# Whole f32 keys for the later blocks, and a carry in hi and lo, in a stick-breaking attention

**Profiler page.** How to read it: one execution, slowest core, us unless ns; L and a number is a source line. 1 busy time by engine, 2 the same in 40 slices (tenths; PEclk the granted TensorE clock), 3 DMA queues, 4 the chain that set the end, 5 groups by cost and what they waited for, 6 DMA issues and landing times.

```text
span 282.8 us, 3857 instructions; the slowest of 8 cores (280.0 to 282.8 us)
## 1 busy us (share of the span) xinstructions
PE 273.5 (97%) x1424; PEld 228.6 (81%) x1424; DVE 178.8 (63%) x243; ACT 175.8 (62%) x250; POOL 30.8 (11%) x48
## 2 busy tenths in 40 slices
PE   8899999999999999999999999999999999999991
PEld 3688888689999999998878875678888888888880
DVE  3468316176821332246766956799899987978973
ACT  3475777565121452337465775668998696887852
POOL 5000000010013223322111230000000000000000
PEclk9999999999999979999999999999999999999997
DMA  6999989379602200024400189999999999999501
GB/s 164 278 314 315 322 279 317 123 218 279 248 0 74 76 0 2 0 74 159 141 0 2 46 249 345 330 355 342 316 359 341 344 341 341 316 331 340 213 0 74
DMA packets 17074, 59.18 MB, mean 209 GB/s; under 512 B 2320, under 2 KB 2448, under 8 KB 17056
## 3 DMA queue, kind: packets, MB, share of 16 engines
q1 hardware_dynamic: 17056, 58.94, 63.2%
HBM read 58.41 MB, written 0.52 MB: 208 GB/s over the span
## 4 chain that ended last, share of the span: by engine, by line
PE 91%; DMA 3%; DVE 2%; ACT 2%; issue 0%; ACTq 0%; DVEq 0%
PE psum L1096 19%; PE psum L1258 16%; PE psum L1235 16%; PE psum L997 14%; PE psum L1125 5%; PE psum L1163 4%; PE psum L1091 3%; PE psum L1139 3%; PE psum L1150 3%; PE psum L1181 2%; DMA x_raw<-xt 2%; PE psum L1045 2%; PE psum L1029 1%; DMA head<-head 1%; PE psum L1246 1%; PE psum L1092 1%
## 5 line engine op out<-in xcount | busy, mean ns | idle before, releaser
L721 DVE TENSOR_TENSOR rc_lo<-raw,rc_hi 128x1024 fp32r<-128x1024 f32 x49 | 57.0, 1219 | 7.7 <-ACT rc_hi L531 7.7
L721 DVE TENSOR_TENSOR rb_lo<-raw,rb_hi 128x1024 fp32r<-128x1024 f32 x39 | 46.6, 1220 | 19.7 <-ACT rb_hi L531 19.3
L1096 PE MATMUL psum<-xt_hl,rb_hi 128*128 128x352 f32 (+2 forms) x224 | 52.4, 320 | 0.3 <-DVE kf L798 0.3
L531 ACT ACTIVATE rc_hi<-raw 128x1024 fp32r<-128x1024 f32 x49 | 48.3, 1048 | 0.2 <-DMA raw<-w_all 0.2
L531 ACT ACTIVATE rb_hi<-raw 128x1024 fp32r<-128x1024 f32 x39 | 39.9, 1051 | 11.7 <-PE psum L1096 9.5
L1096 PEld LDWEIGHTS psum<-xt_hl,rb_hi 128*128 128x128 f32 x224 | 38.4, 191 | 0.5 <-issue 0.4
L997 PE MATMUL psum<-wv_hi,xt_hl 128*128 128x512 f32 x112 | 35.1, 393 | 0.9 <-DVE xt_hl L738 0.9
L1096 PE MATMUL psum<-xt_hl,rb_lo 128*128 128x352 f32 (+2 forms) x112 | 35.5, 317 | 0.0
L997 PEld LDWEIGHTS psum<-wv_hi,xt_hl 128*128 128x128 f32 x112 | 21.1, 188 | 6.0 <-issue 1.3
L997 PE MATMUL psum<-wv_lo,xt_hl 128*128 128x512 f32 x56 | 21.9, 392 | 0.0
L1096 PEld LDWEIGHTS psum<-xt_hl,rb_lo 128*128 128x128 f32 x112 | 21.3, 190 | 0.0
(11 more groups left out here) (190 smaller groups left out, 524.2 us busy)
## 6 DMA issues: line engine op xcount, KB each, us to landing
raw<-w_all SPq DMA_DIRECT2D x91, 512.0 KB, 11.6
row<-x_rows SPq DMA_DIRECT2D x9, 512.0 KB, 6.4
x_raw<-xt SPq DMA_DIRECT2D x7, 520.0 KB, 11.1
x_tok<-x_rows SPq DMA_DIRECT2D x1, 512.0 KB, 4.9
g_final_b<-g_final SPq DMA_DIRECT2D x1, 512.0 KB, 11.1
out<-o_buf SPq DMA_DIRECT2D x2, 256.0 KB, 2.2
head<-head SPq DMA_DIRECT2D x1, 396.0 KB, 3.7
x_raw<-xt SPq DMA_DIRECT2D x1, 256.0 KB, 5.0
```

The source lines that it names most:

```text
L531: nc.scalar.activation(parts(n)[0], raw[raw_slot(n)][:], ACT.Copy).then_inc(hi_done, 1)
L721: nc.vector.tensor_tensor(lo, raw[raw_slot(n)][:], hi.bitcast(F32), ALU.subtract).then_inc(lo_done, 1)
L1096: ins = nc.tensor.matmul(dst, w, x, start=(k == 0 and i == 0), stop=(k == KT - 1 and i == len(passes) - 1))
```

**Old kernel.**

| | before |
|---|---|
| time, median of 3 runs | 286.62 us (283.55 to 286.96) |
| the profiled execution's own time | 284.52 us |
| its span, first to last instruction | 282.8 us |
| TensorE matmul (PE) busy | 273.5 us, 97% |
| TensorE weight load (PEld) busy | 228.6 us, 81% |
| VectorE (DVE) busy | 178.8 us, 63% |
| ScalarE (ACT) busy | 175.8 us, 62% |
| GpSimd (POOL) busy | 30.8 us, 11% |
| chain that ended last | PE 91%, DMA 3%, DVE 2%, ACT 2% |

**Computes.**

```python
z = jnp.einsum("bhqd,bhkd->bhqk", qb, kb) * scale
mask = jnp.arange(end)[None, :] < jnp.arange(start, end)[:, None]
log_keep = jnp.where(mask, jax.nn.log_sigmoid(-z), 0.0)
between = lax.cumsum(log_keep, axis=3, reverse=True) - log_keep
a = jnp.where(mask, jnp.exp(jax.nn.log_sigmoid(z) + between), 0.0)
outs.append(jnp.einsum("bhqk,bhkd->bhqd", a, v[:, :, :end].astype(jnp.float32)))
```

**Modification.** The first 400 key columns (meta tokens and blocks 0 to 2) stay in hi and lo. The keys of blocks 3 to 7 are written once, in f32, straight out of PSUM into `k_tail`, and their logits are one f32 matmul with `q_tail`, an f32 copy of the queries, for each pair. The cuts of a key unit go from 352, 352 and 336 columns to 400, 320 and 320; only the first is split. In the first group VectorE splits the carry into `l_hi` and `l_lo`, and the carry's matmul becomes two in fp32r. `later` has one pair of buffers for both groups, zeroed again by GpSimd before the second.

```diff
+WHOLE_KEYS = 3
+K_SPLIT = N_META + P * WHOLE_KEYS
+Q_WHOLE = PW - 2 * OWN * WHOLE_KEYS
...
-    K_CUTS = [(0, 352), (352, 352), (704, 336)]
+    K_CUTS = [(0, K_SPLIT), (K_SPLIT, 320), (K_SPLIT + 320, 320)]
...
+    def halved(u):
+        return UNITS[u][0] == "k" and UNITS[u][2] == 0
+
     def k_rank(u):
-        return sum(UNITS[i][0] == "k" for i in range(u))
+        return sum(halved(i) for i in range(u))
...
                     if i == 0:
-                        pool.wait_ge(later_zero, 1)
+                        if t == NT:
+                            pool.wait_ge(s_ready, NT)
+                            nc.gpsimd.memset(later[:], 0.0).then_inc(later_zero, 1)
+                        pool.wait_ge(later_zero, g + 1)
                         pool.wait_ge(sp_made, t + 1)
                         if n:
                             pool.wait_ge(later_added, g * (NT - 1) + n)
                             pool.wait_ge(s_ready, t)
+                            pool.wait_ge(l_lo_made, min(t, NT) - 1)
...
             def queries_hi():
...
+                    nc.scalar.activation(q_tail[r, :, :].rearrange("p a (b t) -> p a b t", t=2 * OWN)[..., j * OWN:(j + 1) * OWN],
+                                         psum[r, 4, :].rearrange("p (a b t) -> p a b t", a=PAIRS, b=NB)[:, :, WHOLE_KEYS:, :],
+                                         ACT.Copy, scale=HD ** -0.5).then_inc(q_tail_made, 1)
...
                 dve.wait_ge(proj_ready, u + 1)
-                if k_rank(u) >= 2:
-                    dve.wait_ge(k_lo_made, k_rank(u) - 1)
-                nc.vector.tensor_tensor(kf[:, k_rank(u) % 2, 0:w], psum[:, u % 2, 0:w], r_row[:, c0:c0 + w],
-                                        ALU.mult).then_inc(proj_free, 1)
+                if halved(u):
+                    if k_rank(u) >= 2:
+                        dve.wait_ge(k_lo_made, k_rank(u) - 1)
+                    dst = kf[:, k_rank(u) % 2, 0:w]
+                else:
+                    dst = k_tail[p][:, c0 - K_SPLIT:c0 - K_SPLIT + w]
+                nc.vector.tensor_tensor(dst, psum[:, u % 2, 0:w], r_row[:, c0:c0 + w], ALU.mult).then_inc(proj_free, 1)
...
                 nc.vector.tensor_tensor(s_parts[1], v, s_parts[0].bitcast(F32), ALU.subtract).then_inc(sp_split, 1)
+                if t:
+                    o = 2 * OWN * (TILES[t][0] + 1)
+                    sums = later[:, t % 2, :, o:PW]
+                    dve.wait_ge(later_added, t)
+                    dve.wait_ge(s_ready, t)
+                    nc.vector.tensor_copy(l_hi[:, :, o:PW], sums).then_inc(l_hi_made, 1)
+                    dve.wait_ge(l_hi_made, t)
+                    nc.vector.tensor_tensor(l_lo[:, :, o:PW], sums, l_hi[:, :, o:PW].bitcast(F32), ALU.subtract).then_inc(l_lo_made, 1)
...
             def logits(t):
...
+                        if b >= WHOLE_KEYS:
+                            ks = slice(keys(b).start - K_SPLIT, keys(b).stop - K_SPLIT)
+                            ins = nc.tensor.matmul(z, k_tail[p][:, ks], q_tail[:, p, Q_WHOLE - width(b):], start=False, stop=True,
+                                                   skip_group_check=True)
+                            continue
...
                 if t % NT:
-                    pe.wait_ge(later_added, t // NT * (NT - 1) + t % NT)
                     n = PW - 2 * OWN * (blocks[0] + 1)
-                    ins = nc.tensor.matmul(both(z, t, blocks[0])[:, :, width(blocks[0]) - n:], neg_one[:, 0:m].bitcast(F32),
-                                           later[:, t // NT, t % NT % 2, :, PW - n:], start=False, stop=True,
-                                           skip_group_check=True)
+                    if t < NT:
+                        pe.wait_ge(l_lo_made, t)
+                        ones_of, sums_of = neg_one[:, 0:m], (l_hi, l_lo)
+                    else:
+                        pe.wait_ge(later_added, t - 1)
+                        ones_of, sums_of = neg_one[:, 0:m].bitcast(F32), (later[:, t % NT % 2],)
+                    for s in sums_of:
+                        ins = nc.tensor.matmul(both(z, t, blocks[0])[:, :, width(blocks[0]) - n:], ones_of, s[:, :, PW - n:],
+                                               start=False, stop=True, skip_group_check=True)
```

More of the change, by code:

```diff
@@ L99, in trunk @@
     RB = region(LP * 4)
-    KF = region(2 * 352 * 4)
+    KF = region(2 * K_SPLIT * 4)
     RING = region(3 * 2 * CW * 4)
@@ L122, in trunk @@
     diag_lo = at("diag_lo", [P, LP], F32R, KR + 4096 + LP * 4)
-    k_hl = [at(f"k_hl{p}", [P, 2, LP], F32R, KR + p * 2 * LP * 4) for p in range(PAIRS)]
+    k_hl = [at(f"k_hl{p}", [P, 2, K_SPLIT], F32R, KR + p * KHALF) for p in range(PAIRS)]
+    k_tail = [at(f"k_tail{p}", [P, LP - K_SPLIT], F32, KR + p * KHALF + 2 * K_SPLIT * 4) for p in range(PAIRS)]
+    Q_AT_END = KR + 3 * KHALF + 2 * K_SPLIT * 4 + (LP - K_SPLIT) * 4
+    q_tail = at("q_tail", [P, PAIRS, Q_WHOLE], F32, Q_AT_END)
     q_hi = at("q_hi", [P, PAIRS, PW], F32R, QR)
@@ L128, in trunk @@
     x_tok = at("x_tok", [P, D], F32, RB)
-    kf = at("kf", [P, 2, 352], F32, KF)
+    kf = at("kf", [P, 2, K_SPLIT], F32, KF)
     ones = at("ones", [P, P], F32, KF)
@@ L140, in trunk @@
     a_buf = at("a_buf", [P, 2, BANK], F32, o + 16384)
-    later = at("later", [P, 2, 2, 2, PW], F32, o + 20480)
+    later = at("later", [P, 2, 2, PW], F32, o + 20480)
+    l_hi = at("l_hi", [P, 2, PW], F32R, o + 24576)
+    l_lo = at("l_lo", [P, 2, PW], F32R, o + 26624)
     ht_hi = at("ht_hi", [P, KT, P], F32R, o)
@@ L357, in trunk @@
         v_ready, v_saved = sem("v_ready"), sem("v_saved")
-        q_part, q_saved, q_turned, q_hi_made, q_lo_made = (
-            sem("q_part"), sem("q_saved"), sem("q_turned"), sem("q_hi_made"), sem("q_lo_made"))
+        q_part, q_saved, q_turned, q_hi_made, q_lo_made, q_tail_made = (
+            sem("q_part"), sem("q_saved"), sem("q_turned"), sem("q_hi_made"), sem("q_lo_made"), sem("q_tail_made"))
         proj_ready, proj_free, k_hi_made, k_lo_made = sem("proj_ready"), sem("proj_free"), sem("k_hi_made"), sem("k_lo_made")
@@ L365, in trunk @@
         later_zero, later_added, sp_hi_made = sem("later_zero"), sem("later_added"), sem("sp_hi_made")
+        l_hi_made, l_lo_made = sem("l_hi_made"), sem("l_lo_made")
         s_ready, a_made, a_used = sem("s_ready"), sem("a_made"), sem("a_used")
@@ L475, in _ @@
                 nc.gpsimd.memset(q[:].bitcast(F32), 0.0).then_inc(consts_made, 1)
+            pool.wait_ge(x_lo_done, len(X_PARTS))
+            nc.gpsimd.memset(q_tail[:], 0.0).then_inc(consts_made, 1)
             def split_k(u):
@@ L485, in _ @@
             for u in range(UNIT_ATTN):
-                if UNITS[u][0] == "k":
+                if halved(u):
                     split_k(u)
             for u in units_in(-1):
-                split_k(u)
+                if halved(u):
+                    split_k(u)
             def add_later(t):
@@ L503, in add_later @@
                             pool.wait_ge(s_ready, t)
+                            pool.wait_ge(l_lo_made, min(t, NT) - 1)
                     else:
                         pool.wait_ge(pool_step, steps[0])
-                    old = later[:, g, n % 2 if i == 0 else (n + 1) % 2, :, o:PW]
-                    ins = nc.gpsimd.tensor_tensor(later[:, g, (n + 1) % 2, :, o:PW], old, src, ALU.add)
+                    old = later[:, n % 2 if i == 0 else (n + 1) % 2, :, o:PW]
+                    ins = nc.gpsimd.tensor_tensor(later[:, (n + 1) % 2, :, o:PW], old, src, ALU.add)
                     if i < len(TILES[t % NT]) - 1:
@@ L590, in queries_hi @@
                 act.wait_ge(q_turned, 1)
-                act.wait_ge(consts_made, 10)
+                act.wait_ge(consts_made, 11)
                 for j in range(2):
                     r = slice(HD * j, HD * (j + 1))
+                    nc.scalar.activation(q_tail[r, :, :].rearrange("p a (b t) -> p a b t", t=2 * OWN)[..., j * OWN:(j + 1) * OWN],
+                                         psum[r, 4, :].rearrange("p (a b t) -> p a b t", a=PAIRS, b=NB)[:, :, WHOLE_KEYS:, :],
+                                         ACT.Copy, scale=HD ** -0.5).then_inc(q_tail_made, 1)
                     nc.scalar.activation(q_hi[r, :, :].rearrange("p a (b t) -> p (a b) t", b=NB)[:, :, j * OWN:(j + 1) * OWN],
@@ L602, in _ @@
                     queries_hi()
-                if UNITS[u][0] == "k":
+                if halved(u):
                     k_high(u)
             for u in units_in(-1):
-                k_high(u)
+                if halved(u):
+                    k_high(u)
             nc.scalar.preload_act_table_set("natural_log_exp_and_others")
@@ L1103, in logits @@
                     pe.wait_ge(q_lo_made, 2)
-                    pe.wait_ge(k_lo_made, 6 * (g + 1))
+                    pe.wait_ge(q_tail_made, 2)
+                    pe.wait_ge(k_lo_made, 2 * (g + 1))
+                    pe.wait_ge(proj_free, UNIT_ATTN if g == 0 else UNIT_CONV)
                 if t >= Z_RING:
```

**Predicted.** The prediction took TensorE's matmuls as the limit where the change acts. It summed 286.6 - 2.3 (logits) - 1.6 (carry) = 282.7 us, with a range of 280.0 to 286.0 us.

**Effect.** Run time went down by 1.1%.

The changed kernel takes 282.7 us (median of 10 runs) against 285.65 us for the kernel before (10 runs). The ratio is 0.989, with a 95% interval from 0.987 to 0.992: about 3 us, or 1%, faster, less than the bound of 2%. In one of the ten runs of the changed kernel (315.4 us), and in one of twelve of the carry's part alone (313.0 us), the cores of one die showed a clearly lower granted clock than the others; the ratios leave such runs out.

What follows compares the result with a forecast made beforehand.

Steps and rivals of the forecast that it cites:

- The place of the limit: Where the change acts, TensorE's matmuls run with hardly a gap; work taken away shortens the span almost one for one.
- Logits: Logits of blocks 7 to 3: six split matmuls become two f32, saving 1.15 us a group, 2.3 us in both.
- Carry: First group's six carries: split passes instead of f32 matmuls on TensorE save about 1.6 us.
- VectorE's new work stays hidden: Cast and subtraction for each carry, some 1.2 us with handoffs, run between slots' sums 4 to 8 us apart, expected hidden.
- worst case: VectorE hands over late, 1 us or more in each of eight slots, clock stays low: some 293 us; over 2% slower 0.08.
- GpSimd's zeroing has room: Mid-attention: GpSimd's zeroing has over one slot of room and is expected to stay hidden.
- The MLP keeps its length: MLP: TensorE is at 92.16 of 93.20 us, so it should start earlier and keep its length.
- The clock stays low for longer: Short matmuls: the clock, already 0.79, stays low for longer; with late VectorE handovers, some 293 us; over 2% slower 0.08.

Runs made afterwards that it cites:

- the carry's part alone: Kernel before with the split of the first group's carry and one pair of `later` buffers, all keys in hi and lo: 283.5 us against 285.56 us, ratio 0.994.

**Why the prediction was right, and what it missed.**

The main cause of the measured gain is what was forecast: TensorE was busy almost without a gap in the attention, and the change took matmul time from it. From the first mask matmul to the last weighting of the values the median core went from 77.2 to 73.95 us, and TensorE's busy time in it, on core 1, from 77.12 to 73.32 us. Point by point:

- **The place of the limit, right.** The forecast said that work taken from TensorE in the attention shortens the span almost one for one. With the f32 keys alone the attention was 2.3 us shorter, with the split carry alone 1.75 us, and TensorE waited for nothing in either. With both, and GpSimd's addition for block 0 reduced to two columns of each pair, it was 4.1 us shorter, the full sum.
- **Logits, 2.3 us forecast, 2.05 us measured.** The forecast replaced six split matmuls a block by two in f32. The f32 matmuls were sized by the weighting of the values, whose four instructions of up to 128 columns take 0.44 us. The logits' take 0.45 us at 32 columns but 0.53 us at 128 and 0.62 us at 160, each block behind a short mask matmul. With the masks of two blocks left out, twelve of them took 1.39 instead of 1.48 us, two masks of 0.03 us included, while twelve of the weighting take 1.33 us. With the f32 keys alone the attention was 2.3 us shorter, but 0.25 us of that had only moved ahead of the first logits, a stretch that grew from 42.8 to about 43.05 us in every kernel with the new cuts; the first cut of a key unit is now 400 columns wide, so more of the projection falls there (argued from the cuts, not tested by itself).
- **Carry, 1.6 us forecast, 1.75 us measured** with the split carry alone: its six f32 matmuls became pairs in fp32r.
- **VectorE's new work stays hidden, wrong with both parts together.** This is the step that failed. The forecast added the two savings and took VectorE's share, some 1.2 us a carry, to be hidden in each slot. It left out that VectorE is held up when a GpSimd addition to the carry runs beside one of its subtractions (1.65 us for 0.69 us in the first group's block 0): the cast and the subtraction of a carry take 1.78 us at 384 columns with such a meeting and 1.03 us at 448 columns without one. The hold-up is not new with both parts: with the split carry alone VectorE loses the same 1 us, at another subtraction, and its stretch up to the last carry takes the same 11.3 us. There it is hidden, with 0.64 us to spare, since TensorE takes 14.17 us from the third carry to the last. With the shorter logits TensorE needs 13.15 us for this, and then it waits 0.4 us for the last carry's lo part and 0.2 us for a weight. With the addition for block 0 cut short both waits are gone and the attention takes 73.1 instead of 73.95 us: the hold-up costs 0.85 us. The forecast's worst case had VectorE late by its wait for TensorE's previous sums, in each of eight slots. VectorE did pause at such waits, 0.66 to 2.72 us ahead of four carries, but TensorE waited for none of these carries, and in the stretch that ends at TensorE's wait VectorE has no pause.
- **GpSimd's zeroing has room, right.** It runs from 143.95 us for 0.95 us on core 2, and the next addition starts at 147.27 us.
- **The MLP keeps its length, wrong by 0.3 us.** It went from 91.9 to 92.2 us on the median core. The kernel before with nothing but its weights' rings and what lies behind them moved by 384 bytes, as the longer `kf` moves them, has the same 92.2 us.
- **The clock stays low for longer, a part of the worst case, did not come.** In the profiled executions with the new logits it did not fall in the attention on any core (told at the end).

The sum by these terms: 2.3 + 1.75 - 0.8 - 0.25 - 0.3 = 2.7 us, where 3.9 us were forecast. The time forecast, 282.7 us, was met to the digit by luck: it was counted from 286.6 us, the median of three runs; the ten runs of before give 285.65 us, about 1 us less, and the gain, 2.95 us between the medians, was about 1 us smaller than forecast. The two errors cancel.

**What to carry to other kernels.**

When two savings on the limiting engine are added up, look at the slack that each leaves to the engines beside it: here each was worth its full price alone, and the pair lost a fifth of the sum. A GpSimd addition held up VectorE by 1 us with the split carry alone too, but 0.64 us were left to spare; the second saving took TensorE's time for the same stretch down by another 1.0 us, and VectorE came late. Find such a hold-up by one operation's duration against its usual one (1.65 us for 0.69 us), follow that engine to its next pause, and subtract: what it has to spare before the limiting engine needs its work is what further savings may take. And when two kernels differ by less than the spread of the slowest core, compare the length between two marks inside the program on every core: these lengths told 74.9 from 73.95 us where the medians of the times said the same.

**What the runs showed of the hardware that was not expected.**

**Address of a weight ring.** 384 bytes further on in SBUF, the 512-column matmuls that read it take up to 4 ns more (means of 395 for 391 ns and 407 for 404 ns in two groups), some 0.25 us over the 120 of the MLP, and the MLP is 0.3 us longer, on all eight cores of each of the kernels with the longer region. Why is not known; only this one shift was tried.

**GpSimd and VectorE in each other's way.** Where an addition of GpSimd was running when VectorE began a subtraction with two operands in SBUF, the subtraction ended behind the addition: by 0.28 us at 256 columns, 0.34 at 320, 0.41 at 384, 0.48 at 448 (with the split carry alone) and 0.54 at 512. Where the same width is seen alone too (0.56 us at 384, 0.62 at 448, 0.69 at 512) that is 0.14 or 0.15 us less than the subtraction's own time. So the carry's own subtraction took 1.39 us at 384 columns beside an addition, and 0.69 us at 512 columns without one. Where the subtraction began first, by 0.10 us with the f32 keys alone, the addition was the one to take longer, 1.74 us for 1.29 us, and ended 1.15 us behind it.

**The clock at the first logits.** In the kernel before it was at 0.79 from 98.8 to 104.2 us, in the short split matmuls of one core, a mean over its two levels, 1.2 and 2.4 GHz, with the lower one in part of the stretch. The first logits of the changed kernel, windows of core 2:

```profile
101.40:112.00 10.60, 10.60 (x86) 10.44 (x85) 4.87 (x11) 6.75 (x14) 3.12 (x5) 1.00 0.00 0
```

Between 96 and 110 us the granted clock was below full speed in 5 of the 24 cores of the three profiled executions with split logits (two before, two with the split carry alone, one of before with its rings moved), and in none of the 32 cores of the four with f32 logits. Each fall lengthened the attention by 1.6 us (78.8 for 77.2 us), or by 3.2 us on the one core with two times the loss (78.6 for 75.4 us). TensorE was busy without a gap in both kinds. It is a count, not an experiment, and it did not show in the time: over the runs (17 of before, 9 of after) the span of the slowest core went from 283.8 to 281.0 us in the median, that of the median core from 281.6 to 278.9 us, 2.8 and 2.7 us. In kernels with either form the clock also fell on some cores in the first 30 us, ahead of all that the change touches.
